# Three kinds of attention in one kernel: the order of steps on TensorE and ScalarE, biases prepared by GpSimd, one copy for two heads

## The diff under test

Five edits, in `attend_phase` and its callers:

- TensorE's step does the values of unit s-2 ahead of the transposes of unit s-1.
- ScalarE's step does the copies of unit s-1 between the two exponentials of unit s.
- With 256 keys both heads' transposes go into one PSUM bank, two units in turn, and one ScalarE copy takes both.
- Neighbour phase: queries are scaled by a negative factor and GpSimd negates the bias tiles (four buffers in place of two), so the reduction is a minimum and VectorE's negation of the maxima goes.
- Dilated phases: for the odd head of a pair GpSimd makes the bed, slope times distance plus `logs`, in four buffers, and VectorE adds and reduces in one operation. The even head stays with two operations.

```diff
-    nc.vector.tensor_scalar(q, q, 64 ** -0.5, None, ALU.mult)
+    nc.vector.tensor_scalar(q, q, -64 ** -0.5, None, ALU.mult)
...
 # attend_phase
-        PT = [[sb(f"pt{r}{h}", [P, slots, P]) for h in range(2)] for r in range(2)]
+        PT = [sb(f"pt{r}", [P, 2, slots, P]) for r in range(2)]
+        together = slots == 2
+        def turned_at(u, h):
+            if together:
+                return ps[:, 4 + u % 2, h * width:(h + 1) * width]
+            return ps[:, 4 + h, 0:width]
...
 # TensorE: this block now stands behind the values of unit s - 2
+                    if 0 <= s - 1 < N:
+                        u = s - 1
+                        for h in range(2):
+                            pe.wait_ge(U.exp, 2 * u + h + 1)
+                            if together and u >= 2:
+                                pe.wait_ge(U.copied, u - 1)
+                            elif not together and u:
+                                pe.wait_ge(U.copied, 2 * u - 1 + h)
+                            for n in range(slots):
+                                mm = nc.tensor.transpose(turned_at(u, h)[:, n * P:(n + 1) * P], S[u % 2][h][:, n * P:(n + 1) * P],
+                                                         cx.ident[:])
+                            mm.then_inc(U.turned, 1)
...
 # ScalarE
+                for s in range(N + 2):
+                    if s < N:
+                        exponential(s, 0)
+                    if 0 <= s - 1 < N:
+                        copy(s - 1)
+                    if s < N:
+                        exponential(s, 1)
...
 # GpSimd, behind the widening of unit u
+                    if after_wide:
+                        after_wide(pool, U, u)
...
 # na_phase: bias 0 and 1 are negated in the projection, the others part by part behind a widening
+        def turn_kind(pool, i, kind):
+            pool.wait_ge(bias_in[i % 4], 16 * (i // 4 + 1))
+            part = bias[i % 4][:, :, kind, :]
+            nc.gpsimd.tensor_scalar(part, part, -1.0, None, ALU.mult).then_inc(bias_turned, 1)
+        def next_bias(pool, U, u):
+            if u // TT < 6 and u % TT < 3:
+                turn_kind(pool, u // TT + 2, u % TT)
-            link(nc.vector.tensor_tensor_reduce(out[:], scores, bias[i % 2][:, h, (0, 1, 1, 2)[t], :], 1.0, NEG, ALU.add, ALU.max,
-                                                m[:, h:h + 1]))
-            if h == 1:
-                nc.vector.tensor_scalar(m[:, 2:4], m[:, 0:2], -1.0, None, ALU.mult).then_inc(U.best, 2)
+            nc.vector.tensor_tensor_reduce(out[:], scores, bias[i % 4][:, h, kind, :], 1.0, -NEG, ALU.add, ALU.min,
+                                           m[:, 2 + h:3 + h]).then_inc(U.best, 1)
...
 # dilated_attention
+            def make_bed(pool, U, u):
+                i, t = u // TT, u % TT
+                if i == 0:
+                    pool.wait_ge(dist_done, t + 1)
+                if u >= 4:
+                    pool.wait_ge(U.best, 2 * (u - 4) + 2)
+                nc.gpsimd.tensor_tensor(beds[u % 4][:], dist[:, t, :], slopes[:, i:i + 1].to_broadcast([P, L]), ALU.mult)\
+                    .then_inc(bed_scaled, 1)
+                pool.wait_ge(bed_scaled, u + 1)
+                nc.gpsimd.tensor_tensor(beds[u % 4][:], beds[u % 4][:], logs[:, t, :], ALU.add).then_inc(bed_done, 1)
+            def first_beds(pool, U, units):      # beside: ahead of the first widening
...
+                for u in range(4):
+                    make_bed(pool, U, u)
+            def next_bed(pool, U, u):            # after_wide
+                if u + 4 < 4 * TT:
+                    make_bed(pool, U, u + 4)
...
+                if h == 1:
+                    u = TT * i + t
+                    dve.wait_ge(bed_done, u + 1)
+                    nc.vector.tensor_tensor_reduce(out[:], scores, beds[u % 4][:], 1.0, -NEG, ALU.add, ALU.min, m[:, 3:4])\
+                        .then_inc(U.best, 1)
+                    return
```

More of the change, by code:

```diff
@@ L2706, in project_heads_phase @@
 def project_heads_phase(nc, cx, tag, norm, split, n_pairs, halves, gains, queries, keys, values, early=None, beside=None, small=None,
-                        latents=None, sines=None, other_load=None, squares_at=None):
+                        latents=None, sines=None, other_load=None, after=None, squares_at=None):
     ps = cx.ps
@@ L2770, in _ @@
                     nc.gpsimd.tensor_tensor(sq_low[j % 2][:], sq[j % 2][:], sq_high[j % 2][:], ALU.subtract).then_inc(square_low, 1)
+                if after:
+                    after(pool)
             @block.tensor
@@ L2973, in attend_phase @@
 def attend_phase(nc, cx, tag, n_pairs, slots, query, key_ranges, key, value, score_op, exp_sign, store, load=None, beside=None,
-                 before_out=None, first=None, keep_busy=0):
+                 after_wide=None, before_out=None, first=None, keep_busy=0):
     ps = cx.ps
@@ L2994, in bank, with copies @@
             return 2 * (u % 2) + h
+        def turned_at(u, h):
+            if together:
+                return ps[:, 4 + u % 2, h * width:(h + 1) * width]
+            return ps[:, 4 + h, 0:width]
+        def copies(u):
+            return u + 1 if together else 2 * u + 2
         with nc.Block() as block:
@@ L3018, in _ @@
                             nc.tensor.matmul(ps[:, 7, :], cx.blk64[:], cx.pos_row[:], start=True, stop=True)
[L3019 to L3028, removed]
                     if 0 <= s - 2 < N:
@@ L3041, in _ @@
                             pe.wait_ge(U.kept, u)
-                        pe.wait_ge(U.copied, 2 * u + 2)
+                        pe.wait_ge(U.copied, copies(u))
                         for n in range(slots):
                             for h in range(2):
-                                mm = nc.tensor.matmul(ps[64 * h:64 * h + 64, 6 + u % 2, 0:P], value(i, h, t, n), PT[u % 2][h][:, n, :],
+                                mm = nc.tensor.matmul(ps[64 * h:64 * h + 64, 6 + u % 2, 0:P], value(i, h, t, n), PT[u % 2][:, h, n, :],
                                                  start=(n == 0), stop=(n == slots - 1))
                         mm.then_inc(U.out, 1)
+                    if 0 <= s - 1 < N:
[10 more added lines that the diff above has]
+                            mm.then_inc(U.turned, 1)
             @block.scalar
@@ L3052, in _, with copy @@
                     first[0](act)
-                for s in range(N + 2):
-                    if 0 <= s - 1 < N:
-                        u = s - 1
+                def copy(u):
+                    if u >= 2:
+                        act.wait_ge(U.out, u - 1)
+                    if together:
+                        act.wait_ge(U.turned, 2 * u + 2)
+                        nc.scalar.copy(PT[u % 2][:].rearrange("p h a q -> p (h a q)"), ps[:, 4 + u % 2, :]).then_inc(U.copied, 1)
+                    else:
@@ L3056, in _ @@
                         for h in range(2):
                             act.wait_ge(U.turned, 2 * u + h + 1)
[L3058 to L3061, removed]
-                    if s < N:
[L3063 to L3071, removed]
+                            nc.scalar.copy(PT[u % 2][:, h, :, :].rearrange("p a q -> p (a q)"), turned_at(u, h)).then_inc(U.copied, 1)
@@ new lines, in exponential @@
+                def exponential(s, h):
+                    m = M[s % 2]
+                    act.wait_ge(U.best, 2 * s + h + 1)
+                    if s >= 2:
+                        act.wait_ge(U.turned, 2 * (s - 2) + h + 1)
+                        act.wait_ge(U.inverted, s - 1)
+                    src = S[s % 2][h][:] if score_op else ps[:, bank(s, h), :]
+                    nc.scalar.activation(S[s % 2][h][:], src, ACT.Exp, scale=exp_sign, bias=m[:, 2 + h:3 + h],
+                                         accum_out=m[:, 4 + h:5 + h]).then_inc(U.exp, 1)
@@ L3133, in na_phase, with turn_bias @@
         bias = [sb(f"bias{r}", [P, 2, 3, 256]) for r in range(2)]
-        bias_in = [ctx.enter_context(nc.semaphore(f"na_bias_in{r}")) for r in range(2)]
+        bias_in = [ctx.enter_context(nc.semaphore(f"na_bias_in{r}")) for r in range(4)]
         def bias_load(sp, i):
-            sp.dma_start(bias[i % 2][:], d["na_bias"][i]).then_inc(bias_in[i % 2], 16)
+            sp.dma_start(bias[i % 4][:], d["na_bias"][i]).then_inc(bias_in[i % 4], 16)
         edges_at = -(-nc.sbuf_base // 32) * 32
+        bias_turned = ctx.enter_context(nc.semaphore("na_bias_turned"))
+        def turn_bias(pool, i):
+            pool.wait_ge(bias_in[i], 16)
+            nc.gpsimd.tensor_scalar(bias[i][:], bias[i][:], -1.0, None, ALU.mult).then_inc(bias_turned, 3)
+        def turn_kind(pool, i, kind):
+            pool.wait_ge(bias_in[i % 4], 16 * (i // 4 + 1))
+            part = bias[i % 4][:, :, kind, :]
+            nc.gpsimd.tensor_scalar(part, part, -1.0, None, ALU.mult).then_inc(bias_turned, 1)
         edges = sb("edges", [P, 2, D])
@@ L3147, in fill_edges @@
             pool.wait_ge(edges_done, 4)
```

(43 more changed lines are left out.)

## What the kernel has to compute

```python
# neighbourhood attention, 16 heads: every query sees a window of 16 columns by all 8 rows
s = q @ k.T / 8 + rpb[relative_row, relative_column]      # outside the window: -1e30
# dilated attention, 8 heads, three (window, dilation) pairs (128, 1), (512, 4), (2048, 16)
s = q @ k.T / 8 - slope[head] * abs(pos_q - pos_k)        # slope = 2 ** -(head + 1)
o = sum over the pairs, weighted by their softmax denominators
# latent attention, 8 heads of 64 + 32 channels
s = (q_nope @ k_nope.T + q_rope @ k_rope.T) * 96 ** -0.5
# each: p = softmax(s), o = p @ v
```

## The kernel as it stood

| What | us |
| --- | --- |
| Median of 3 runs (lowest to highest) | 3013.02 (3012.51 to 3015.49) |
| The profiled execution: its own time | 3010.71 |
| Its span | 3008.9 |
| TensorE busy in the span | 2906.1 (97%) |
| VectorE, ScalarE, GpSimd busy | 1765.0 (59%), 1313.7 (44%), 214.7 (7%) |
| First latent stretch, 1879.5 to 1940.0 | 60.50, TensorE busy 60.20 |
| One widening of a dilated unit on GpSimd | 0.295 |

### Profiler output for the unedited kernel

How to read it: one execution, slowest core, us unless ns; L and a number is a source line. 1 busy time by engine, 2 the same in 40 slices (tenths; PEclk the granted TensorE clock), 3 DMA queues, 4 the chain that set the end, 5 groups by cost and what they waited for, 6 DMA issues and landing times. The chain is left out here.

```text
span 3008.9 us, 47845 instructions
## 1 busy us (share of the span) xinstructions
PE 2906.1 (97%) x20088; PEld 2310.8 (77%) x20088; DVE 1765.0 (59%) x2421; ACT 1313.7 (44%) x2015; POOL 214.7 (7%) x353
## 2 busy tenths in 40 slices
PE   8999888999999999999999999999999999999999
PEld 6756777888888786788888875688888865788887
DVE  5357775696864767487784577553333586543332
ACT  4234443442434537443334546654152556553241
POOL 0400000100000111000000212000000212000000
PEclk9999999999999999999999999999999999999999
DMA  5310001556523231365643220023222310123222
GB/s 168 98 62 3 4 3 58 147 176 226 173 86 105 78 111 65 88 203 197 188 130 102 89 86 1 30 86 102 94 96 96 96 60 2 58 85 100 95 98 84
DMA packets 224165, 287.97 MB, mean 96 GB/s; under 512 B 8031, under 2 KB 164103, under 8 KB 217808
## 3 DMA queue, kind: packets, MB, share of 16 engines
q1 hardware_dynamic: 213632, 226.32, 23.8%
q0 software_dynamic: 8448, 54.34, 5.3%
q10 hardware_dynamic: 1872, 4.26, 0.4%
HBM read 280.70 MB, written 2.10 MB: 94 GB/s over the span
## 5 line engine op out<-in xcount | busy, mean ns | idle before, releaser
L240 DVE TENSOR_TENSOR weights_operand<-weights,weights_operand 128x2048 fp32r<-128x2048 f32 x196 | 448.8, 2290 | 450.2 <-ACT weights_operand L234 439.7
L234 ACT CAST weights_operand<-weights 128x2048 fp32r<-128x2048 f32 x196 | 374.0, 1908 | 511.9 <-PE ps L248 505.4
L246 PE MATMUL ps<-ffn_h_high,weights_operand 128*128 128x512 f32 x704 | 274.5, 390 | 2.2 <-PEq L507 2.2
L248 PE MATMUL ps<-ffn_h_high,weights_operand 128*128 128x512 f32 x704 | 273.9, 389 | 0.0
L247 PE MATMUL ps<-ffn_h_low,weights_operand 128*128 128x512 f32 x704 | 273.9, 389 | 0.0
L246 PE MATMUL ps<-mlp_h_high,weights_operand 128*128 128x512 f32 x512 | 200.3, 391 | 2.5 <-DVE mlp_h_low L828 2.1
L248 PE MATMUL ps<-mlp_h_high,weights_operand 128*128 128x512 f32 x512 | 199.3, 389 | 0.0
L247 PE MATMUL ps<-mlp_h_low,weights_operand 128*128 128x512 f32 x512 | 199.2, 389 | 0.0
L246 PE MATMUL ps<-weights_operand,mlp_hid_high 128*128 128x512 f32 x512 | 199.2, 389 | 0.0
L247 PE MATMUL ps<-weights_operand,mlp_hid_high 128*128 128x512 f32 x512 | 199.2, 389 | 0.0
L248 PE MATMUL ps<-weights_operand,mlp_hid_low 128*128 128x512 f32 x512 | 199.2, 389 | 0.0
(11 more groups left out here) (582 smaller groups left out, 6171.9 us busy)
## 6 DMA issues: line engine op xcount, KB each, us to landing
mod_w<-in_w_mod POOLq DMA_DIRECT2D x48, 1024.0 KB, 5.2
weights<-in_ffn_w_up SPq DMA_DIRECT2D x88, 512.0 KB, 5.2
weights<-in_w_mlp_in SPq DMA_DIRECT2D x32, 1024.0 KB, 5.3
weights<-in_w_mlp_out SPq DMA_DIRECT2D x32, 1024.0 KB, 5.0
weights<-in_ffn_w_down SPq DMA_DIRECT2D x24, 768.0 KB, 4.4
weights<-in_mix_w_in SPq DMA_DIRECT2D x13, 1024.0 KB, 5.3
weights<-in_na_w_qkv SPq DMA_DIRECT2D x12, 1024.0 KB, 5.1
weights<-in_w_in SPq DMA_DIRECT2D x12, 1024.0 KB, 5.4
```

The lines of the kernel that those rows point to most:

```text
L234: nc.scalar.copy(st.high[s][:], st.raw[s][:]).then_inc(st.high_done, 1)
L240: nc.vector.tensor_tensor(st.low[s][:], st.raw[s][:], st.high[s][:], ALU.subtract).then_inc(st.split_done, 1)
L246: nc.tensor.matmul(out, lh, rh, start=start, stop=False)
L248: return nc.tensor.matmul(out, ll, rh, start=False, stop=stop)
```

## Expected

The prediction had TensorE and ScalarE waiting for each other in neighbour units, and GpSimd bounding dilated units. Its -9.5 us (neighbour) and +11 us (dilated) summed to near no change: 3014 us, range 3002 to 3026.

## Measured

The edit cost 0.63% of the run time.

The changed kernel is slower: 3034.80 us in the median of 4 runs (3029.40 to 3040.63) against 3013.01, ratio 1.0063 with a 95% interval of 1.0047 to 1.0080 (the two medians alone give 1.0072). The profiled execution of it took 3029.40 us, with a span of 3027.6 against 3008.9.

A forecast was written before the change was run, and what follows sets the result against it.

The forecast's parts named there:

- -9.5 us in the neighbour phase: Neighbour phase: 0.3 us saved on each of 32 units, about 9.5 us back.
- +11 us in the dilated phases: Both dilated phases: 5 us per layer lost at the start and little after it, 11 us more for both.
- a neighbour unit at 1.87 us: Neighbour phase: a unit falls from 2.3 us (2.17 mid-phase) to about 1.87, as TensorE gets other work during the exponentials.
- would allow about 3.1: Dilated phases: with one 0.681 us VectorE operation gone, TensorE's own work would allow about 3.1 us per unit.
- The start: Dilated phases: first widening waits behind four beds, ready about 11 us in, some 6 later; 5 us lost per layer.
- The units after the start: Dilated phases: GpSimd's 2.8 to 3.0 us plus 0.5 for contention, about 3.4 us per unit, GpSimd-bound; little lost.
- the prediction's way to a slower kernel: Dilated phases: one-SBUF-operand VectorE operations also delay GpSimd; bed cycle near 3.9 us, 10 us lost per layer, 3025 us; slower overall 0.33.
- TensorE full, no change expected: Latent phases: TensorE busy 60.20 of 60.50 us, its work only reordered, so they stay as they are.

## Review

### Why the prediction was wrong

The prediction was 3014 us, no change, as a sum of -9.5 us in the neighbour phase and +11 us in the dilated phases, with 3026 us as the upper bound. The kernel took 3034.8 us, 21.8 us above the median of before. **The main cause is the beds, the odd heads' biases that GpSimd makes in the two dilated phases. These phases took 19.4 us more in the traces, 12.0 us of it at their starts and 7.2 us in the units after. With the beds alone taken out again they took 13.9 us less, and the ratio to before fell from 1.0063 to 1.0025; the other 5.4 us stayed with the new order of steps. The beds alone, put on the kernel before, cost 9.6 us. Nothing came back elsewhere but 0.6 us in each latent phase.**

- **The step that failed first: a neighbour unit at 1.87 us, 9.5 us back.** Measured: no difference from the first neighbour scores to the first dilated ones (654.85 and 654.84 us), and 2.10 us per middle unit in both kernels. The step read the phase's means, TensorE busy 69.70 of 73.60 us, as two engines waiting for each other, and set a unit below TensorE's own time, which these means alone put at 69.70/32 = 2.18 us. Cut into start and middle, the trace of before shows TensorE busy 53.57 of 54.00 us in the middle. The change did all that it should on ScalarE and VectorE, and both then waited for TensorE. The edits of this phase were not tried one by one.
- **The same step for the dilated phases: TensorE's own work "would allow about 3.1" us per unit.** Its busy time in the first dilated phase before, 52.43 us for 16 units, is 3.28 each. In the middle of that phase (1801 to 1841) TensorE was busy 40.00 of 40.00 us, at 3.32 us per unit. In the new order the shortest pace seen is 3.365: with GpSimd making only the first four beds it was busy 30.00 of 30.00 us at that pace. So VectorE's relief won nothing in this order, even with no bed made after the fourth. In the old order there was a little to win: with the beds on the kernel before every other unit took 3.22 us.
- **The start: right in kind and nearly in size.** Forecast were 5 us per layer from the first widening standing behind four beds, ready 11 us after the phase begins; measured were 12.0 us instead of 7.2, and a loss of 5.6 and 6.5 us. With three beds ahead instead of four TensorE's wait went from 3.64 to 1.88 us and the start was 2.4 and 2.9 us shorter, which shows the cause. Not counted were two things: the granted clock, 0.50 over 6 us, with the values at 1.97 us instead of 1.09, and the new order, which has the values, and with them the wait for the widening, ahead of the transposes. With the same beds on the kernel before the start lost only 2.8 and 3.9 us, and with TensorE's old order alone put back into the changed kernel 3.8 and 4.9.
- **The units after the start: a wait seen from one side only.** The prediction took a GpSimd operation of 1.30 us that lasted 2.12 beside VectorE as GpSimd being held up, added 0.5 us to GpSimd's cycle and got about 3.4 us per unit and next to no loss after the start. Measured were 3.61 us per unit and a loss of 7.2 us. GpSimd was not the bound: it needed 1.07 and 1.39 us for a bed's two operations and 0.29 for the widening, 2.75 in all. The wait goes both ways: VectorE's reduction, when it began during GpSimd's addition, ended 0.54 to 0.55 us after it, and the addition, when it came second, 1.12 to 1.14 us after the reduction. VectorE's reduction of two SBUF tiles went from 0.69 to 1.13 us on average, up to 1.75. When that reduction read PSUM in place of one SBUF tile, with GpSimd's work the same, it took 690 to 692 ns and the units settled at 3.365 us. GpSimd's addition then took 1.28 us at most, so operations of VectorE with one operand in SBUF, the prediction's way to a slower kernel, did not hold it up.
- **The order of steps was taken as free.** Without the beds the changed kernel still took 1.0025 of the time of before (1.0015 to 1.0034), with 3.50 us per dilated unit and the start as before. ScalarE's copies stand there behind an exponential that waits 0.89 us for VectorE's even head; that this makes the 3.50 is likely but was not isolated.
- **The latent phases: TensorE full, no change expected.** They are full, and the new order made a unit 3.88 us instead of 3.92; with TensorE's old order put back alone it was 3.92 again. That gave 0.6 us per phase, from the first unit's scores to the sixteenth's.

Put the measured terms in the sum (0 for -9.5, 19.4 for 11, 1.6 from code ahead of the phases, and -2.2 behind the two latent phases' first scores, of which the latent phases are -1.3) and it gives, but for rounding, the 18.7 us between the two profiled spans. The median of the changed kernel lies 5.4 us above its profiled execution; where these lie was not traced.

### What to carry to other kernels

Before pricing relief of one engine, cut its phase into start, middle and end: a mean of 93 or 95% busy can be a full engine between two idle ends, and then relief elsewhere buys little or nothing. A busy share of 100% is in turn no proof of a limit: in the old order TensorE was shown busy throughout at 3.32 us per unit, and yet single units took 3.22. Work moved to GpSimd has two prices beside its own time: its place in that queue ahead of something that another engine waits for, and the waits of VectorE operations with two operands in SBUF, which were gone here where one operand was read from PSUM. When engines are reordered, try the orders in pairs: of the four pairings here with the beds, three were measured, at 3.49 (both old), 3.61 (both new) and 3.94 us per unit (ScalarE's new, TensorE's old).

### What was not expected of the hardware

A tile of 128x512 multiplied by the constant -1 on GpSimd took 1.49 us, longer than the product of such a tile with a column spread over it (1.04 us alone) and the sum of two tiles (1.27 us alone). And the order of the same TensorE instructions has a price: in a dilated unit the eight transposes took 0.82 us, from their first weight load to the next instruction's, when the transpose of the widened sums followed them (old order, with the beds on the kernel before), and 1.02 us when scores followed (new order, with four beds made). That transpose took 0.31 us in the old order and 0.26 in the new, so 0.15 us is left, the step from 3.22 to 3.365 us per unit.
